# A decoder step's stage hand-over: root and scaled outputs in PSUM, the fourth unit's weights rounded earlier

### Which function is being tuned?

```python
h = x + 0.5 * rms_norm(swiglu(rms_norm(x, f1_pre), f1_wg, f1_wu, f1_wd), f1_post)
u = rms_norm(h, m_pre)
p_all = u @ w_in
...
y = jnp.concatenate([ya, yb, yc, yd], axis=-1) @ w_out
h = h + rms_norm(y, m_post)
h = h + 0.5 * rms_norm(swiglu(rms_norm(h, f2_pre), f2_wg, f2_wu, f2_wd), f2_post)
```

### Which lines change?

The root goes to a PSUM bank (except before the very last output), and the product of output and root goes to two further PSUM banks in turn; VectorE's multiplication then reads one operand from SBUF and one from PSUM, and so does its addition to the residual. Besides, ScalarE rounds the next stage's fourth unit right after the root, before the eight tiles, where it did so after them.

```diff
+        ROOT, SCALED = mb[1][:, 0:NT], (mb[2][:, 0:NT], ub[3][:, 0:NT])
...
+        def fourth_unit(l, phase):
+
+            first = PHASES[phase][0]
+            return dict(width=COLS, slot=3, number=l * UNITS + first + 3, turn=l * (UNITS // RING) + first // RING)
+
+        def final(l, q):
+
+            return q == 2 and l == L - 1
...
-                rsqrt(l, "ry_ready", 2 * q, rs_y[:, :], NORM, 1.0 / D, **half)
-                if q == 2 and l == L - 1:
+                rsqrt(l, "ry_ready", 2 * q, rs_y[:, :] if final(l, q) else ROOT, NORM, 1.0 / D, **half)
+                if final(l, q):
                     return
+                round_unit(act, fourth_unit(l + (q == 2), ("in", "gu1", "gu0")[q]), 1)
                 for k in range(KD):
                     act.wait_ge(*at(l, "h_ready", 8 * q + k + 1))
...
                 def gate_up(i, s, reps, lead):
-                    round_unit(act, lead, reps)
+                    if not (isinstance(i, int) and i == 0 and s == 0 and (l, q) != (0, 0)):
+                        round_unit(act, lead, reps)
...
                 def inp(i, s, reps, lead):
-                    round_unit(act, lead, reps)
+                    if s >= 1:
+                        round_unit(act, lead, reps)
...
-                        dve.tensor_tensor(z_t[:, k % 2, :], yg[:, k, :], rs_y[:, :], ALU.mult).then_inc(*sig("z_ready"))
+                        dve.tensor_tensor(SCALED[k % 2], yg[:, k, :], ROOT, ALU.mult).then_inc(*sig("z_ready"))
                     if 1 <= k <= KD:
                         dve.wait_ge(*at(l, "z_ready", 8 * q + k))
-                        dve.tensor_tensor(resid[:, k - 1, :], resid[:, k - 1, :], z_t[:, (k - 1) % 2, :], ALU.add)\
+                        dve.tensor_tensor(resid[:, k - 1, :], resid[:, k - 1, :], SCALED[(k - 1) % 2], ALU.add)\
                            .then_inc(*sig("h_ready"))
```

More of the change, by code:

```diff
@@ L1308, in feed_forward @@
                 output_squares(l, q)
-                if not (q == 2 and l == L - 1):
+                if not final(l, q):
                     input_squares(l, q)
```

### What did one profiled run look like?

How to read it: one execution, slowest core, us unless ns; L and a number is a source line. 1 busy time by engine, 2 the same in 40 slices (tenths; PEclk the granted TensorE clock), 3 DMA queues, 4 the chain that set the end, 5 groups by cost and what they waited for, 6 DMA issues and landing times.

```text
span 1136.7 us, 24159 instructions
## 1 busy us (share of the span) xinstructions
PE 1080.8 (95%) x8956; PEld 1036.9 (91%) x8956; DVE 739.0 (65%) x967; ACT 552.0 (49%) x887; POOL 350.0 (31%) x440
## 2 busy tenths in 40 slices
PE   6999999998999999999999999999889899999998
PEld 6999999786779899999989999997767789999997
DVE  5666644689985766654486665439899766666443
ACT  6544454552256654454464445436422666444542
POOL 3322210325933322220132222113477343222200
PEclk9999999998899999999999999999988999999999
DMA  7666676351535366656636655853425255665561
GB/s 266 211 182 182 184 226 188 95 185 48 177 94 189 117 200 183 179 171 182 191 110 188 185 182 176 247 177 124 119 71 163 67 187 175 184 181 183 171 185 54
DMA packets 63747, 186.93 MB, mean 164 GB/s; under 512 B 9514, under 2 KB 19762, under 8 KB 63538
## 3 DMA queue, kind: packets, MB, share of 16 engines
q1 hardware_dynamic: 63666, 185.81, 53.5%
HBM read 182.40 MB, written 3.38 MB: 163 GB/s over the span
## 4 chain that ended last, share of the span: by engine, by line
PE 77%; DVE 15%; ACT 4%; issue 3%; DMA 0%; SPq 0%; DVEq 0%; ACTq 0%
PE ub L300 16%; PE ub L302 16%; PE ub L301 16%; PE quad L300 8%; PE quad L301 8%; PE quad L302 8%; DVE w_lo L287 3%; DVE yg L1060 2%; DVE resid L981 2%; DVE z_t L978 2%; ACT w_hi L279 1%; DVE proj L1231 1%; PE ub L320 1%; PE quad L583 1%; PE ub L321 1%
## 5 line engine op out<-in xcount | busy, mean ns | idle before, releaser
L287 DVE TENSOR_TENSOR w_lo<-raw,w_hi 128x1024 fp32r<-128x1024 f32 x336 | 443.2, 1324 | 348.4 <-ACT w_hi L279 348.1
L279 ACT ACTIVATE w_hi<-raw 128x1024 fp32r<-128x1024 f32 x336 | 343.0, 1026 | 291.0 <-PE ub L302 204.3
L300 PE MATMUL ub<-hg_hi,w_hi 128*128 128x264 f32 x960 | 282.2, 294 | 2.2 <-DVE proj L1231 2.2
L301 PE MATMUL ub<-hg_lo,w_hi 128*128 128x264 f32 x960 | 278.0, 290 | 0.0
L302 PE MATMUL ub<-hg_hi,w_lo 128*128 128x264 f32 x960 | 277.5, 289 | 0.0
L300 PE MATMUL ub<-act_hi,w_hi 128*128 128x264 f32 x704 | 200.5, 285 | 0.0
L302 PE MATMUL ub<-act_hi,w_lo 128*128 128x264 f32 x704 | 200.0, 284 | 0.0
L301 PE MATMUL ub<-act_lo,w_hi 128*128 128x264 f32 x704 | 199.1, 283 | 0.0
L300 PE MATMUL quad<-hg_hi,w_hi 128*128 128x264 f32 x688 | 196.3, 285 | 0.8 <-DVE w_lo L287 0.8
L301 PE MATMUL quad<-hg_lo,w_hi 128*128 128x264 f32 x688 | 194.9, 283 | 0.0
L302 PE MATMUL quad<-hg_hi,w_lo 128*128 128x264 f32 x688 | 194.8, 283 | 0.0
(11 more groups left out here) (260 smaller groups left out, 1398.3 us busy)
## 6 DMA issues: line engine op xcount, KB each, us to landing
raw<-in_w_gu SPq DMA_DIRECT2D x176, 512.0 KB, 4.0
raw<-in_w_dn SPq DMA_DIRECT2D x64, 512.0 KB, 4.1
raw<-in_w_in SPq DMA_DIRECT2D x44, 512.0 KB, 3.7
raw<-in_w_dn SPq DMA_DIRECT2D x32, 384.0 KB, 3.5
raw<-in_w_out SPq DMA_DIRECT2D x16, 512.0 KB, 3.5
pages<-in_cache_k SPq DMA_DIRECT2D x32, 128.0 KB, 3.5
pages<-in_cache_v SPq DMA_DIRECT2D x32, 128.0 KB, 3.0
con<-in_con SPq DMA_DIRECT2D x1, 1448.0 KB
```

What stands on the lines that cost most here:

```text
L279: eng.activation(w_hi[:, slot, 0:w], raw[:, slot, 0:w], ACT.Copy).then_inc(*sig("hi_ready", reps))
L287: eng.tensor_tensor(w_lo[:, slot, 0:w], raw[:, slot, 0:w], w_hi[:, slot, 0:w].bitcast(F32), ALU.subtract)\
L300: eng.matmul(out, a_hi, x_hi[:, k0 + k, :], start=(first and k == 0), stop=False)
L301: eng.matmul(out, a_hi, x_lo[:, k0 + k, :], start=False, stop=False)
```

### How long did it take before?

| | |
|---|---|
| Median of 3 runs | 1139.23 us (1138.29 to 1139.86) |
| Profiled execution, time / span | 1138.5 us / 1136.7 us |
| PE, PEld busy | 1080.8 us (95%), 1036.9 us (91%) |
| DVE, ACT, POOL busy | 739.0 us (65%), 552.0 us (49%), 350.0 us (31%) |
| Chain that ended last, by engine | PE 77%, DVE 15%, ACT 4%, issue 3% |
| `resid` L981, `z_t` L978 on that chain | 2% and 2% of the span |

### Did it help?

The kernel now needs 1.3% less time.

The kernel after the change took 1123.70 us (median of 4 runs, 1121.52 to 1127.67) against 1138.76 us before (4 runs, 1137.80 to 1139.86): a ratio of 0.9867, 95% interval 0.9847 to 0.9887, 15.1 us less by the medians. The profiled execution took 1121.5 us with a span of 1119.7 us, where before it was 1136.7 us.

The account below looks back on a forecast made before the run. TensorE was taken to wait in five hand-overs for VectorE, itself held by GpSimd. Five times 1.6 is 8 us, plus 0.7 at the second layer's start: 8.7 us off 1139.2, so 1130.5 us, range 1126 to 1135.

Parts of the forecast that it names:

- the mechanism: In the five hand-overs, TensorE waits for VectorE, which GpSimd holds; PSUM operands should free two of VectorE's three instructions per tile.
- the earlier rounding: Fourth unit's rounding (1.06 us) fits ScalarE's 1.19 us wait for the first tile; TensorE's 0.76 us idle at second layer goes.
- What holds VectorE: In the hand-overs, a VectorE instruction with two SBUF operands seems to wait for GpSimd: 0.98 us instead of 0.42.
- The size per hand-over: Tile period falls from 1.63 to about 1.35 us; TensorE ends the eight tiles 1.5 to 1.8 us earlier.
- the wait left on the low parts: Low parts keep two SBUF operands and meet GpSimd more often, so the whole 0.56 us per addition is not credited.
- the ceiling: Eight tiles need TensorE 8.7 us but took 12.1: about 3.4 us waiting per hand-over, some of it for VectorE.
- The tile-by-tile sum: Durations carried through the eight tiles of a hand-over, giving a period of about 1.35 us instead of 1.63.
- The way to slower: PSUM accesses cost VectorE 0.1 us each, sixteen per hand-over, waits move to low parts: 1143 us; slower at 0.04.

### Why the prediction came out too small

The forecast was 1130.5 us, range 1126 to 1135, faster with a chance of 0.88. The direction and the mechanism were right; the gain of 15.1 us was nearly twice the 8.7 us forecast, and the time lay below the range.

**The main cause of the measured outcome: in the five hand-overs between stages VectorE no longer holds TensorE up by waiting for GpSimd; each fell from 16.2 to 16.4 us to 13.0 to 13.2 us, 16.2 us in all by the two traces.** That GpSimd was the cause, and not something quicker about PSUM, is shown by the kernel before with its GpSimd additions cut to 8 columns, the rest of the sum left out: all of VectorE's operands stayed in SBUF, and its hand-overs fell to 13.03 to 13.21 us all the same, and the kernel took 1126.8 us. That the earlier rounding was not the cause is shown by the change without it: 1122.9 us.

**What holds VectorE (right).** I read that an instruction with two SBUF operands waits until GpSimd's instruction is over, and that one reading PSUM does not. The runs bear it out: in the kernel before, the changed one and four variants, a VectorE instruction with two SBUF operands that began with at least 0.25 us of GpSimd's addition left ended 0.29 to 0.30 us behind it, all 160 times. The Trainium skill states this rule on the page "SBUF — State Buffer", section "Who interferes with whom": an instruction of VectorE with two SBUF inputs contends with a GpSimd instruction that reads SBUF, the later one stands still until the first is done, and one with at most one SBUF input, outside the modes that use two ports, is free. With that the traces agree: up to 0.99 us when met in the kernel before, 0.42 us otherwise, and 0.44 us at most for any scaling or addition with one operand in PSUM, GpSimd busy or not. One thing they add: 0.29 us is less than the 0.42 us that the instruction takes alone, so a part of it is not held up.

**The size per hand-over (the step that failed).** I had put it that the low part, which keeps two SBUF operands, "will meet GpSimd more often", that the period from one of the eight tiles to the next would fall from 1.63 to about 1.35 us, and that a hand-over would gain 1.5 to 1.8 us. The period fell to 1.08 us and a hand-over gained 3.2. The term that was mis-sized is the wait left on the low parts. What came about is a steady order: GpSimd's addition starts while a low part runs, waits some 0.18 us for it (0.94 us in the median, 0.756 at the shortest), and runs beside the two freed instructions, which start 0.34 us apart. It ends about when the next low part begins, so the low part stays at 0.486 us in the median; only the last two of the eight still wait, and TensorE is behind them by then. I had not foreseen this fit, so the larger gain is luck. The fit is what counts: with one more GpSimd addition of 132 columns per tile, the low part took 0.67 us, the period rose to 1.27 us, and the time to 1131.3 us; its hand-overs were 10.6 us longer, 4.5 of them because the sum of squares came late. And both freed instructions are needed to make the room: with only the root in PSUM the kernel took 1133.8 us, with only the scaled outputs 1134.9 us, since GpSimd then ran into the addition or the scaling and the low part.

I had the ceiling in hand: in the trace before, eight tiles at TensorE's 1.09 us leave 3.4 us of waiting per hand-over, and 3.2 of them came back. The tile-by-tile sum hid that VectorE's three instructions, unhindered, follow each other in 1.08 us, just TensorE's pace.

**The earlier rounding (small, and about right).** I gave it 0.7 us at the start of the second layer. With the rounding put back behind the tiles, TensorE waited 0.78 us there, that stage took 1.05 us longer, and the trace has no other wait right behind the hand-overs that the whole change lacks; the times do not resolve it.

**The way to slower (did not come).** I had feared 0.1 us for each PSUM access, a guess that rested on no row. The scaling took 0.43 us against 0.42, the addition 0.42 against 0.42. The Trainium skill, on the page "VectorE: DVE Perf Modes", section "The TRN2 errata — SBUF-src ops pay a fixed extra latency per instruction", gives a fixed 58 cycles from SBUF to SBUF and 120 from PSUM to SBUF at 0.96 GHz, by which my estimate would be 0.06 us more for each instruction reading PSUM; the traces show no such cost for the addition, which reads one operand from each, and the measurement decides.

### What carries over to other kernels?

Where VectorE and GpSimd work side by side, look for VectorE instructions that take twice their usual time and end a fixed moment behind GpSimd's; moving one of two SBUF operands to a free PSUM bank takes them out of the other's way, at a cost of 0.01 us at most in these runs. Do not count freed instructions one by one: what matters is whether the stretch between two instructions that still conflict is long enough for GpSimd's whole instruction. If it is, the gain is the full distance to the next limit, here TensorE's pace; if not, the wait moves to the next instruction with two SBUF operands: with only the root or only the scaled outputs in PSUM, 77% and 54% of the hand-overs' gain stayed out.

### What did the runs show of the hardware beyond that?

The four runs of the changed kernel lie between 1121.5 and 1127.7 us, in step with TensorE's granted clock over the whole run: 0.987, 0.986, 0.984 and 0.981 for 1121.5, 1122.9, 1124.5 and 1127.7 us. This does not hold for every kernel: the change without the earlier rounding took 1122.1 us at 0.984 and 1123.8 us at 0.986. One place where the clock falls was seen in the kernel before with short GpSimd additions, in the first mixer (columns as above):

```profile
288.00:292.00 4.00, 3.65 (x47) 3.56 (x44) 3.93 (x6) 0.90 (x4) 4.00 (x6) 0.69 0.91 317
292.00:296.00 4.00, 2.19 (x15) 1.98 (x13) 4.00 (x6) 1.59 (x2) 4.00 (x5) 0.89 0.79 246
296.00:300.00 4.00, 3.27 (x15) 3.30 (x16) 3.94 (x7) 0.00 (x0) 4.00 (x6) 0.54 0.67 198
300.00:304.00 4.00, 4.00 (x19) 3.50 (x18) 4.00 (x5) 1.06 (x1) 4.00 (x5) 0.61 0.00 0
304.00:308.00 4.00, 4.00 (x16) 2.31 (x15) 3.93 (x9) 0.60 (x2) 4.00 (x6) 0.82 0.73 202
308.00:312.00 4.00, 4.00 (x26) 3.88 (x25) 3.93 (x8) 0.30 (x1) 3.77 (x5) 0.75 0.28 60
312.00:316.00 4.00, 4.00 (x19) 2.31 (x18) 4.00 (x10) 0.76 (x1) 0.00 (x0) 1.00 0.18 72
```

From 288.46 us TensorE ran 32 matmuls of two columns each, in the slice in which the granted clock fell (0.69), and in the next 4 us only 15 matmuls, waiting 2.5 us for VectorE. From 296 to 304 us the clock stood close to the lower level of 1.2 GHz (0.54 and 0.61, where 1.00 is 2.4 GHz), and it was whole again only after 312 us. In the profiled execution of the changed kernel it fell in the same place (0.65, then 0.57) and was whole from 300 us on. Why it lasts longer in some executions was not tried.
